# A second norm from sums collected with the output tiles, and four weight units tile by tile

## The chip, the cores and the metric

The kernel runs on one core of a Trainium2 chip. The core has a matrix engine (TensorE, PE in the profile; its weight loads are PEld), a vector engine (VectorE, DVE), an activation engine (ScalarE, ACT), a general engine (GpSimd, POOL) and queues that issue transfers (SyncE, SP). The metric is the time of one execution on the device in microseconds; of several executions the median is taken.

## The reference

Two transformer blocks run one after the other on 512 tokens of width 1024, in float32. The change is in block b, whose three sublayers have one frame:

```python
def sublayer(h, i, fn, resid_w):
    u = rms_norm(h, norm_pre[l, i]) * (1.0 + scale) + shift
    return h + resid_w * gate * rms_norm(fn(u), norm_post[l, i])

h = sublayer(h, 0, swiglu 1, 0.5)
h = sublayer(h, 1, token_mixer, 1.0)
h = sublayer(h, 2, swiglu 2, 0.5)
```

So the output of each sublayer is normed, scaled and added to the stream h, and the next sublayer starts with the norm of the new h. With x the old stream, y the scaled output and r the reciprocal root of the output's mean square, the new stream is x + r y, and the sum of its squares over the width is the sum of x x, plus 2 r times the sum of x y, plus r r times the sum of y y.

## The kernel before, in words

Everything lies transposed: 128 partitions of the width by 512 tokens, 8 such tiles for a stream of width 1024. Every product of a weight and an activation is made from two parts of each (hi and lo), as three matmuls (`three_passes`, L311). The weights come as one long sequence of units of 128x1024 that SP loads into a ring of four raw buffers. For each unit ScalarE writes the hi part (`act_split`, L283), then GpSimd the lo part (`pool_split`, L295); each runs three units ahead of TensorE (LOOKAHEAD), and a buffer of the split ring is free again when TensorE has used the unit that lay in it four units before. Each engine has its program in order; the waits between them are on counters, written out by hand.

Two places matter. Between block b's first feed forward (stage b.ffn1.down) and its mixer's projection (b.in.fm), and between the mixer's output projection (b.out) and the second feed forward (b.ffn2.up), stands the same chain. Each of the eight output tiles lands in one of PSUM's banks 0 to 3; ScalarE squares it (`act_square`, L1048), VectorE keeps the scaled tile y (`dve_keep_output`, L1097) and adds the square into a running sum `ssq` (`dve_into_ssq`, L1039). A tile of b.ffn1.down is three units long, a tile of b.out is one unit. TensorE sums `ssq` over the partitions ahead of the end (`pe_sums_ahead`, L338), in b.out between the sixth and the seventh of the last unit's eight pieces, and the last square after it. Then come a root, a reciprocal, the diagonal of the result and a matmul with ones that spreads it over the partitions (`pe_rows`, L370). VectorE scales each y by it and adds it to x, GpSimd makes three of the eight additions (`dve_add_normed` L1106, `pool_add_normed` L1124). For the second norm ScalarE squares the eight new x, TensorE sums them with eight matmuls, and root, reciprocal, diagonal and rows follow a second time (`act_rstd_again` L407, `pe_mean_square_again` L356). At last x is scaled and split into hi and lo tiles, `hs` (`dve_normed_to_hs` L477, `act_hs` L512, `pool_hs_odd` L504), and TensorE starts on the next stage's first two units together, tile by tile as `hs` comes (`pe_first_pair`, L534). Small matmuls that compute nothing (`pe_hold`, L331) fill TensorE's waits.

In b.ffn2 some of the feed forward's tiles are made by a scheme of seven products for eight (`pe_seven`, L738). It needs combinations of `hs` that VectorE makes in the first two tiles of the stage (`dve_before_seven`, L931, beginning with `h_sum`, L937).

Of the kernel before, what the change touches and what calls it, by code (L numbers as in the profile page):

```python
# [15 lines left out]
P = 128  # L16
T = 512
# [90 lines left out]
class Kernel:  # L108
# [26 lines left out]
    def place_tiles(self):  # L135
# [17 lines left out]
        (self.y1,), _ = place(start, ("y_over_hs", [P, KD, T], F32))  # L153
        (self.a_s,), behind = place(region + 128, ("ffn_act", [P, 2, KF, T], F32R))
# [165 lines left out]
    LATE = ("a.ffn1", "a.in", "a.ffn2")  # L320
    POOL_TILES = (1, 3, 5)
# [15 lines left out]

    def pe_sums_ahead(self, n):  # L338
# [16 lines left out]

    def pe_mean_square_again(self, n):  # L356

        nc, sem, to, at = self.nc, self.sem, self.to, self.at
        for j in range(KD):
            nc.tensor.wait_ge(sem("x_squared"), at("x_squared", n, j))  # L360
            nc.tensor.matmul(self.ps[:, 0, :], self.ones[:, :], self.tmp[:, j % 4, :], start=j == 0,  # L361
                             stop=j == KD - 1).then_inc(sem("x_summed"), to("x_summed", n, j))
        self.pe_hold(3)
        nc.tensor.wait_ge(sem("rs"), at("rs", n))
        for b in range(TB):
            mm = nc.tensor.matmul(self.ps[:, 1, b:b + 1], self.sq[:, 1, b * P:(b + 1) * P], self.ones[:, 0:1], start=True,
                                  stop=True)
        mm.then_inc(sem("mean_square"), to("mean_square", n))
# [38 lines left out]
    def act_rstd_again(self, n):  # L407
        nc, sem, to, at = self.nc, self.sem, self.to, self.at
        for j in range(KD):
            self.x_ready(nc.scalar, n, j)  # L410
            if j >= 4:
                nc.scalar.wait_ge(sem("x_summed"), at("x_summed", n, j - 4))
            nc.scalar.activation(self.tmp[:, j % 4, :], self.x[:, j, :], ACT.Square).then_inc(
                sem("x_squared"), to("x_squared", n, j))
        nc.scalar.wait_ge(sem("x_summed"), at("x_summed", n, KD - 1))
# [3018 lines left out]
```

## Time and profile before

| | us |
|---|---|
| median of 3 runs | 2643.36 (2643.19 to 2644.25) |
| profiled execution, its own time | 2641.46 |
| span of the profiled execution | 2640.1 |
| TensorE busy in the span | 2562.8 (97%) |
| VectorE / ScalarE / GpSimd busy | 1003.6 / 968.7 / 1276.1 |
| mean granted TensorE clock | 0.997 |

The span runs from the first to the last instruction of one profiled execution; busy time of an engine counts its own instructions. A line number such as L315 is that of the kernel printed above, and a line in a helper stands for all its callers. TensorE's busy time includes the matmuls that fill its waits.

### The profile page before, as it was taken

Reading aid. Unit: us, or ns where it says so; the run is one execution under the profiler, and the core shown is the slowest. Engines: PE = TensorE matmul, PEld = TensorE weight load, DVE = VectorE, ACT = ScalarE, POOL = GpSimd, SP = SyncE. Lnnn points to the kernel's source line nnn. Section 1 sums busy time; section 2 is a strip of 40 time slices with the busy share of each in tenths; the row PEclk is TensorE's granted clock in tenths of the full one; section 3 lists DMA queues with packets and bytes.
Section 4 is the critical chain, followed back from the end, with each engine's and each line's share of the span. In section 5 each row is a group of like instructions: output and inputs, shape, how many; then the busy total and the mean of one; then the engine's idle time right before and its main releaser. Section 6 shows DMA issues by size and latency. Waiting matters only on the chain.

```text
span 2640.1 us, 31573 instructions
## 1 busy us (share of the span) xinstructions
PE 2562.8 (97%) x12622; PEld 2096.9 (79%) x12622; DVE 1003.6 (38%) x1654; ACT 968.7 (37%) x1586; POOL 1276.1 (48%) x638
## 2 busy tenths in 40 slices
PE   8999999998999999999999999999998899999998
PEld 7888888867667888888887888887876688799886
DVE  4222111186885113444313455213037522674112
ACT  4223221316775223322223222223257633455221
POOL 4444445546885444444444544454444444334453
PEclk9999999999999999999999999999999999999999
DMA  4222323412001323455432555332320133123231
GB/s 166 96 96 88 105 79 107 136 57 80 1 1 52 109 96 96 140 181 186 147 98 71 180 190 180 121 96 64 104 80 7 40 96 96 56 96 120 92 96 60
DMA packets 87346, 261.59 MB, mean 99 GB/s; under 512 B 10528, under 2 KB 11808, under 8 KB 87200
## 3 DMA queue, kind: packets, MB, share of 16 engines
q1 hardware_dynamic: 83888, 255.46, 29.9%
q10 hardware_dynamic: 3312, 4.12, 0.5%
q8 instruction: 100, 1.64, 0.3%
q14 instruction: 46, 0.38, 0.0%
HBM read 257.44 MB, written 2.10 MB: 98 GB/s over the span
## 4 chain that ended last, share of the span: by engine, by line
PE 85%; DVE 6%; ACT 4%; issue 2%; POOL 2%; DMA 0%; SPq 0%; ACTq 0%; DVEq 0%
PE ps L315 75%; PE ps L734 4%; POOL prob L2153 1%; ACT prob L2097 1%; PE ps L361 1%; PE ps L327 1%; PE ps L1328 1%; PE ps L1410 1%; DVE att_lo L1628 0%; PE ps L1912 0%; PE ps L2517 0%; ACT split_ring L293 0%; PE ps L1335 0%; PE ps L374 0%; DVE turned L2198 0%
## 5 line engine op out<-in xcount | busy, mean ns | idle before, releaser
L302 POOL TENSOR_TENSOR split_ring<-raw_ring,split_ring 128x1024 fp32r<-128x1024 f32 x396 | 985.3, 2492 | 1069.9 <-ACT split_ring L293 1069.8
L315 PE MATMUL ps<-hs,split_ring 128*128 128x512 f32 x5568 | 1279.6, 391 | 13.7 <-DVE hs L430 9.1
L315 PEld LDWEIGHTS ps<-hs,split_ring 128*128 128x128 f32 x5568 | 1043.2, 188 | 234.6 <-POOL split_ring L302 10.7
L293 ACT ACTIVATE split_ring<-raw_ring 128x1024 fp32r<-128x1024 f32 x396 | 415.4, 1051 | 408.9 <-PE ps L315 393.5
L315 PE MATMUL ps<-ffn_act,split_ring 128*128 128x512 f32 x2112 | 480.3, 389 | 0.0
L315 PEld LDWEIGHTS ps<-ffn_act,split_ring 128*128 128x128 f32 x2112 | 396.2, 188 | 82.2
L645 ACT ACTIVATE ffn_act<-tmp 128x512 fp32r<-128x512 f32 x78 | 49.3, 632 | 344.2 <-DVE tmp L691 344.2
L2153 POOL TENSOR_SCALAR prob<-prob,small 128x512 f32<-128x512 f32 (+3 forms) x128 | 139.4, 1107 | 23.4 <-DVE small L2191 23.4
L315 PE MATMUL ps<-split_ring,hs 128*128 128x512 f32 (+1 forms) x480 | 102.2, 373 | 0.0
L315 PEld LDWEIGHTS ps<-split_ring,hs 128*128 128x128 f32 x480 | 85.3, 188 | 15.8 <-issue 1.0
L1085 DVE SCALAR_TENSOR_TENSOR x<-ps,x 128x512 f32<-128x512 f32 x24 | 16.6, 691 | 210.9 <-PE ps L315 210.9
L687 DVE TENSOR_TENSOR tmp<-ps,sq 128x512 f32<-128x512 f32 x44 | 30.4, 691 | 173.1 <-PE ps L315 173.1
L691 DVE TENSOR_TENSOR tmp<-ps,tmp 128x512 f32<-128x512 f32 x34 | 23.5, 690 | 185.8 <-PE ps L315 185.8
L1101 DVE TENSOR_SCALAR y_over_hs<-ps,coef 128x512 f32<-128x512 f32 x16 | 12.0, 751 | 215.8 <-ACT sq L1052 215.8
L642 ACT ACTIVATE tmp<-tmp 128x512 f32<-128x512 f32 x44 | 27.8, 632 | 128.0 <-DVE tmp L676 128.0
L696 DVE TENSOR_TENSOR ffn_act<-tmp,ffn_act 128x512 fp32r<-128x512 f32 x78 | 62.0, 796 | 29.6 <-ACT ffn_act L645 29.6
L2097 ACT ACTIVATE prob<-ps,small 128x512 f32<-128x512 f32 (+3 forms) x128 | 65.8, 531 | 8.4 <-DVE small L2171 8.0
L676 DVE TENSOR_TENSOR tmp<-ps,sq 128x512 f32<-128x512 f32 x44 | 30.4, 691 | 97.6 <-PE ps L315 88.0
L2860 DVE TENSOR_TENSOR tmp<-tmp,ps 128x512 f32<-128x512 f32 x26 | 17.4, 686 | 131.1 <-PE ps L315 130.0
L734 PE MATMUL ps<-t_hi,split_ring 128*128 128x256 f32 x320 | 60.9, 283 | 1.2 <-DVE split_ring L970 1.2
L1912 PE MATMUL ps<-ident,prob 128*128 128x128 f32 x320 | 49.8, 278 | 7.3 <-POOL prob L2153 6.6
L642 ACT ACTIVATE tmp<-ps 128x512 f32<-128x512 f32 x34 | 20.3, 598 | 95.4 <-PE ps L315 95.4
(391 smaller groups left out, 2990.6 us busy)
## 6 DMA issues: line engine op xcount, KB each, us to landing
raw_ring<-in_wstream SPq DMA_DIRECT2D x380, 512.0 KB, 3.5
ada_w<-in_w_ada SPq DMA_DIRECT2D x96, 256.0 KB, 3.8
raw_ring<-in_wstream SPq DMA_DIRECT2D x32, 384.0 KB, 3.0
sq<-in_w_ada SPq DMA_DIRECT2D x48, 256.0 KB, 3.6
x<-in_x_t SPq DMA_DIRECT2D x4, 512.0 KB, 6.5
decay<-in_decay ACTq DMA_DIRECT2D x8, 256.0 KB, 2.7
out_t<-x SPq DMA_DIRECT2D x8, 256.0 KB, 2.0
raw_ring<-in_wstream SPq DMA_DIRECT2D x4, 304.0 KB, 2.8
```

The costliest lines, as they stand in the source:

```text
L293: nc.scalar.activation(self.split[:, s, 0, :], self.raw[:, s, :], ACT.Copy).then_inc(self.sem("unit_hi"), 1)
L302: nc.gpsimd.tensor_tensor(self.split[:, s, 1, :], self.raw[:, s, :], self.split[:, s, 0, :].bitcast(F32), ALU.subtract).then_inc(self.sem( ...
L315: mm = self.nc.tensor.matmul(out, lhs, rhs, start=first and j == 0, stop=last and j == 2)
L642: nc.scalar.activation(self.tmp[:, f, :], gate, ACT.Silu).then_inc(sem("silu"), to("silu", pre, t, f))
L645: nc.scalar.activation(self.a_s[:, 0, 2 * t + f, :], self.tmp[:, 2 + f, :], ACT.Copy).then_inc(sem("act_hi"), to("act_hi", pre, t, f))
L676: nc.vector.tensor_tensor(self.tmp[:, f, :], self.ps[:, u, :], self.rs, ALU.mult).then_inc(sem("gate_scaled"), to("gate_scaled", pre, t, f))
L687: nc.vector.tensor_tensor(up, self.ps[:, u, :], self.rs, ALU.mult).then_inc(sem("up_scaled"), to("up_scaled", pre, t, f))
L696: nc.vector.tensor_tensor(self.a_s[:, 1, 2 * t + f, :], self.tmp[:, 2 + f, :], self.a_s[:, 0, 2 * t + f, :].bitcast(F32), ALU.subtract).th ...
L734: mm = self.nc.tensor.matmul(out, w, x[:, k, :], start=opens and k == 0 and i == 0, stop=k == 3 and i == 2, skip_group_check=True)
L1912: mm = nc.tensor.transpose(bank[:, j * P:(j + 1) * P], self.prob_n[:, kind, col:col + P], self.ident[:, :])
L2097: e = nc.scalar.activation(self.prob_n[:, kind, dst:dst + n], self.ps[:, i, col:col + n], ACT.Exp, bias=self.small[:, k:k + 1], scale=-1.0 ...
L2153: s = nc.gpsimd.tensor_scalar(x, x, self.small[:, 16 + k:17 + k], None, ALU.mult)
```

## The change

It acts in block b, at the two places named.

- With each output tile j more is collected. ScalarE squares the tile a second time, scaled (y y), and squares the next tile of x (x x). VectorE multiplies the tile, scaled, with x (x y). VectorE adds x y and y y to running sums, GpSimd adds x x. There is one buffer for the newest y y and one for the newest x y, so the square of tile j waits until that of tile j - 1 is added.
- `pe_sums_ahead` sums three running sums in place of one, and waits for all three.
- At the end TensorE makes four sets of column sums. VectorE works out the second mean square with five operations on 128x4, and the two roots and their diagonals follow each other before most of y is scaled. The eight squares, the eight matmuls and the copy of the second norm are gone.
- VectorE scales y, adds it to x and makes the input of `hs` tile by tile in one loop (`dve_joint_norm`); GpSimd alternates its additions with its lo parts (`pool_joint_norm`).
- TensorE starts the next stage with four units in place of two, tile by tile (`pe_first_four_normed`). The fourth unit is split earlier, between the roots, and the stage's own loop leaves it out.
- In b.ffn2 `h_sum` is made before the first tile's product in place of after it.

The parts of the diff that the steps below speak of:

```diff
+    def pe_joint_sums(self, n):
+        nc.tensor.wait_ge(sem("squared"), at("squared", n, KD - 1))
+        self.pe_column_set(self.sq[:, (KD - 1) % 2, :], 4, 0).then_inc(sem("mean_square"), to("mean_square", n))
+        nc.tensor.wait_ge(sem("x_summed"), at("x_summed", n, KD - 1))
+        self.pe_column_set(self.sums[:, 2, :], 5, 2)
+        nc.tensor.wait_ge(sem("squared"), at("squared", n, "kept", KD - 1))
+        self.pe_column_set(self.sums[:, 4, :], 5, 1)
+        nc.tensor.wait_ge(sem("ssq"), at("ssq", n, "crossed", KD - 1))
+        self.pe_column_set(self.sums[:, 3, :], 5, 0).then_inc(sem("mean_square"), to("mean_square", self.JOINT[n]))
     def pe_sums_ahead(self, n):
         nc.tensor.wait_ge(sem("ssq"), at("ssq", n, KD - 2))
+        if n in self.JOINT:
+            self.pe_column_set(self.ssq, 4, 0, True)
+            nc.tensor.wait_ge(sem("ssq"), at("ssq", n, "kept", KD - 2))
+            self.pe_column_set(self.sums[:, 0, :], 5, 0, True)
+            self.pe_column_set(self.sums[:, 1, :], 5, 1)
+            return
...
+    def act_joint_roots(self, post):
+        nc.scalar.wait_ge(sem("mean_square"), at("mean_square", post))
+        self.act_root(post, self.ps[:, 4, 0:4], self.tiny[:, 0:4])
+        self.act_split(self.first_unit(n) + LOOKAHEAD)
+        nc.scalar.wait_ge(sem("two_roots"), at("two_roots", "square", n))
+        self.act_root(n, self.small[:, 16:20], self.small[:, 20:24])
...
+    def dve_joint_norm(self, post, y, gain, shift):
...
+        nc.vector.tensor_tensor(outer, twice, r, ALU.mult).then_inc(sem("two_roots"), to("two_roots", "outer", n))
...
+        scale_y(0)
+        scale_y(1)
+        add(0)
+        nc.vector.wait_ge(sem("root"), at("root", n))
+        nc.vector.reciprocal(outer, self.small[:, 20:24]).then_inc(sem("rstd"), to("rstd", n))
+        nc.vector.wait_ge(sem("rstd"), at("rstd", n))
+        self.dve_diagonal(n, outer, self.sq[:, 1, :])
+        nc.vector.wait_ge(sem("rstd_rows"), at("rstd_rows", n))
         for j in range(KD):
+            self.x_ready(nc.vector, n, j)
             if j >= 4:
+                lo = self.hs_lo_by(j - 4)
+                nc.vector.wait_ge(sem(lo), at(lo, n, j - 4))
+            nc.vector.scalar_tensor_tensor(self.tmp[:, j % 4, :], self.x[:, j, :], gain[:, j:j + 1], self.ps[:, 6, :],
+                                           ALU.mult, ALU.mult).then_inc(sem("scaled"), to("scaled", n, j))
+            if j + 2 < KD:
+                scale_y(j + 2)
+                add(j + 2)
+            if j not in self.POOL_TILES:
+                self.dve_hs_lo(n, j, self.tmp[:, j % 4, :], shift)
...
+    def pool_joint_stage(self, name, n, per_tile):
+        for i, (t, u, g) in enumerate(self.units(name)):
+            self.pool_split(g + LOOKAHEAD)
+            j = i // per_tile + 1
+            if i % per_tile == per_tile - 1 and j < KD:
+                nc.gpsimd.wait_ge(sem("x_squared"), at("x_squared", n, j))
+                nc.gpsimd.tensor_tensor(self.sums[:, 2, :], self.sums[:, 2, :], self.sums[:, 5, :], ALU.add).then_inc(
+                    sem("x_summed"), to("x_summed", n, j))
+        self.pool_split(self.first_unit(self.JOINT[n]) + LOOKAHEAD)
...
+    def pe_first_four_normed(self, n, g):
+        nc.tensor.wait_ge(sem("unit_lo"), g + 4)
+        for j in range(KD - 2):
+            self.pe_hs_ready(n, j)
+            for u in range(4):
+                self.three_passes(self.ps[:, u, :], slice(j * P, (j + 1) * P), self.hs[:, 0, j, :], self.hs[:, 1, j, :],
+                                  (g + u) % RING, j == 0, False)
+        self.pe_hs_ready(n, KD - 2)
+        self.pe_hs_ready(n, KD - 1)
+        for u in range(4):
+            for j in (KD - 2, KD - 1):
+                mm = self.three_passes(self.ps[:, u, :], slice(j * P, (j + 1) * P), self.hs[:, 0, j, :],
+                                       self.hs[:, 1, j, :], (g + u) % RING, False, j == KD - 1)
+            mm.then_inc(sem("unit_used"), 1)
...
+    def act_square_joint(self, coef):
+            self.act_square_output(stage, j, bank, g)
+            if j >= 2:
+                nc.scalar.wait_ge(sem("ssq"), at("ssq", n, "kept", j - 1))
+            nc.scalar.activation(self.sums[:, 4 if j > 0 else 1, :], self.ps[:, bank, :], ACT.Square,
+                                 scale=coef[:, j:j + 1]).then_inc(sem("squared"), to("squared", n, "kept", j))
+            for k in (0, 1) if j == 0 else (j + 1,):
+                if k == KD:
+                    continue
+                if k >= 2:
+                    nc.scalar.wait_ge(sem("x_summed"), at("x_summed", n, k - 1))
+                nc.scalar.activation(self.sums[:, 5 if k > 0 else 2, :], self.x[:, k, :], ACT.Square).then_inc(
+                    sem("x_squared"), to("x_squared", n, k))
...
     def dve_keep_output(self, y, coef):
+            nc.vector.wait_ge(sem("squared"), at("squared", n, j))
+            if n in self.JOINT:
+                nc.vector.wait_ge(sem("squared"), at("squared", n, "kept", j))
+                if j >= 2:
+                    nc.vector.wait_ge(sem("ssq"), at("ssq", n, "kept", j - 1))
+                nc.vector.scalar_tensor_tensor(self.sums[:, 3 if j > 0 else 0, :], self.ps[:, bank, :], coef[:, j:j + 1],
+                                               self.x[:, j, :], ALU.mult, ALU.mult).then_inc(
+                    sem("ssq"), to("ssq", n, "crossed", j))
+            nc.vector.tensor_scalar(y[:, j, :], self.ps[:, bank, :], coef[:, j:j + 1], None, ALU.mult).then_inc(
+                sem("resid"), to("resid", stage, j))
             self.dve_into_ssq(n, j)
+            if n in self.JOINT and 0 < j < KD - 1:
+                nc.vector.wait_ge(sem("ssq"), at("ssq", n, "crossed", j))
+                nc.vector.tensor_tensor(self.sums[:, 0, :], self.sums[:, 0, :], self.sums[:, 3, :], ALU.add).then_inc(
+                    sem("ssq"), to("ssq", n, "products", j))
+                nc.vector.tensor_tensor(self.sums[:, 1, :], self.sums[:, 1, :], self.sums[:, 4, :], ALU.add).then_inc(
+                    sem("ssq"), to("ssq", n, "kept", j))
...
-        self.pe_mean_square("b.post2")
-        self.pe_hold(9)
-        self.pe_rows("b.post2", 7, self.rs)
-        self.pe_hold(18)
-        self.pe_mean_square_again("b.ffn2")
-        self.pe_hold(9)
-        self.pe_rows("b.ffn2", 6, self.rs)
-        self.pe_hold(16)
+        self.pe_joint_sums("b.post2")
+        self.pe_rows("b.post2", 7, self.sq[:, 0, :])
+        self.pe_hold(14)
+        self.pe_rows("b.ffn2", 6, self.sq[:, 1, :])
+        self.pe_hold(14)
```

## Rows read from the trace of the kernel before

**Rows 1.** The page, part 4: the chain that ended last, by engine.
```profile
PE 85%; DVE 6%; ACT 4%; issue 2%; POOL 2%; DMA 0%; SPq 0%; ACTq 0%; DVEq 0%
```
**Rows 2.** Chain of waits, 1806 to 1835 us: start, length, engine, line.
```profile
1805.78 2.98 PE ps L315 x13
...
1816.68 6.46 PE ps L361 x14
...
1826.16 1.14 PE ps L374 x2
```
**Rows 3.** Timeline after b.ffn1: start, length, engine, line; idle before and its releaser.
```profile
1829.76 1.63 PE L315 MATMUL ps<-hs,split_ring 128*128 128x512 f32 x6 [0.73 <-DVE hs L501]
...
1852.32 0.69 DVE L1185 COPY p<-ps 128x512 f32<-128x512 f32 x1 [10.19 <-PE ps L315]
```
**Rows 4.** Timeline of b.out: first tile, seventh tile, sums ahead, last tile.
```profile
2216.47 0.60 ACT L1052 ACTIVATE sq<-ps 128x512 f32<-128x512 f32 x1 [5.16 <-PE ps L315]
...
2244.35 0.60 ACT L1052 ACTIVATE sq<-ps 128x512 f32<-128x512 f32 x1 [3.89 <-PE ps L315]
2244.84 1.05 ACT L293 ACTIVATE split_ring<-raw_ring 128x1024 fp32r<-128x1024 f32 x1
...
2248.24 0.95 PE L327 MATMUL ps<-ones,ssq 128*128 128x1 f32 x8
...
2250.72 0.60 ACT L1052 ACTIVATE sq<-ps 128x512 f32<-128x512 f32 x1 [4.82 <-PE ps L315]
```
**Rows 5.** Timeline before the last unit of a.ffn2.down: two column sets, then matmuls.
```profile
1424.29 0.95 PE L327 MATMUL ps<-ones,ssq 128*128 128x1 f32 x8
...
1425.99 4.37 PE L315 MATMUL ps<-ffn_act,split_ring 128*128 128x512 f32 x18
```
**Rows 6.** Timeline, 1028 to 1033 us: VectorE and GpSimd at the same time.
```profile
1028.42 1.75 DVE L430 SCALAR_TENSOR_TENSOR hs<-x,vecs,hs 128x512 fp32r<-128x512 f32 x1 [0.79 <-ACT hs L424]
...
1029.93 2.53 POOL L302 TENSOR_TENSOR split_ring<-raw_ring,split_ring 128x1024 fp32r<-128x1024 f32 x1 [0.32 <-ACT split_ring L293]
...
1030.09 2.92 DVE L1045 TENSOR_TENSOR ssq<-ssq,sq 128x512 f32<-128x512 f32 x1
```
**Rows 7.** Timeline, 2298 to 2303 us: two VectorE operations with a GpSimd one.
```profile
2298.21 1.22 DVE L942 TENSOR_TENSOR t_raw<-h_sum 128x1024 f32<-128x1024 f32 x1
2298.59 3.14 POOL L302 TENSOR_TENSOR split_ring<-raw_ring,split_ring 128x1024 fp32r<-128x1024 f32 x1 [5.64 <-ACT split_ring L293]
2299.35 3.47 DVE L944 TENSOR_TENSOR t_raw<-h_sum 128x1024 f32<-128x1024 f32 x1
```
**Rows 8.** Single lines of the kernel: durations in ns, least, median, most.
```profile
L1112 DVE TENSOR_TENSOR y_over_hs<-y_over_hs,ps x16: 676/680/689, 1812.9 to 2636.1; 128x512 f32<-128x512 f32 x16
...
L1045 DVE TENSOR_TENSOR ssq<-ssq,sq x42: 678/683/2921, 270.1 to 2611.4; 128x512 f32<-128x512 f32 x42
...
L1101 DVE TENSOR_SCALAR y_over_region<-ps,coef x8: 750/751/752, 2217.2 to 2251.4; 128x512 f32<-128x512 f32 x8
...
L484 DVE SCALAR_TENSOR_TENSOR tmp<-x,coef,ps x24: 734/738/748, 1437.0 to 2276.8; 128x512 f32<-128x512 f32 x24
...
L1064 ACT ACTIVATE tmp<-x,vecs x8: 706/708/709, 1325.1 to 1431.7; 128x512 f32<-128x512 f32 x8
...
L509 POOL TENSOR_TENSOR hs<-tmp,hs x9: 1295/1299/1306, 1440.0 to 2276.8; 128x512 fp32r<-128x512 f32 x9
```
**Rows 9.** Stretches: length, busy PE, PEld, DVE, ACT, POOL (instructions), granted clock, DMA share, GB/s.
```profile
852.00:856.00 4.00, 2.50 (x11) 2.06 (x12) 0.31 (x1) 2.89 (x4) 4.00 (x3) 1.00 0.30 81
...
2022.00:2026.00 4.00, 3.42 (x9) 2.90 (x10) 3.17 (x5) 0.48 (x2) 2.95 (x3) 0.58 0.00 0
```
**Rows 10.** Timeline of TensorE: the waits in front of those two stretches.
```profile
853.50 0.50 PE L315 MATMUL ps<-ret_hi,split_ring 128*128 128x512 f32 x1 [2.05 <-POOL split_ring L302]
...
2022.58 0.74 PE L2482 MATMUL ps<-k_hi_b,q_parts_b 128*128 128x512 f32 x1 [1.91 <-ACT prob_b L2370]
```
**Rows 11.** Timeline of b.ffn2, start of the seven products: TensorE's wait.
```profile
2320.01 0.38 PE L734 MATMUL ps<-t_hi,split_ring 128*128 128x256 f32 x1 [1.20 <-DVE split_ring L970]
```

More of the change, by code:

```diff
@@ L153, in place_tiles @@
         (self.y1,), _ = place(start, ("y_over_hs", [P, KD, T], F32))
+        (self.sums,), _ = place(start + KD * T * 4, ("sums_over_hs", [P, KD, T], F32))
         (self.a_s,), behind = place(region + 128, ("ffn_act", [P, 2, KF, T], F32R))
@@ L320 @@
     LATE = ("a.ffn1", "a.in", "a.ffn2")
+    JOINT = {"b.post1": "b.in", "b.post2": "b.ffn2"}
     POOL_TILES = (1, 3, 5)
@@ L557, in pe_ffn @@
         first, last = self.plan[pre + ".up"]["unit"], self.plan[pre + ".up"]["n"] - 1
-        if not late:
+        joint = pre in self.JOINT.values()
+        if joint:
+            self.pe_first_four_normed(pre, first)
+        elif not late:
             self.pe_first_pair_normed(pre, first)
         for t, u, g in self.units(pre + ".up"):
-            if not late and g < first + 2:
+            if not late and g < first + (4 if joint else 2):
                 continue
@@ L618, in act_ffn @@
                 self.act_seven_second(pre, t + 1, 0)
-            elif not (late and g in (first + 1, first + 2)):
+            elif not (late and g in (first + 1, first + 2)) and not (pre in self.JOINT.values() and g == first):
                 self.act_split(g + LOOKAHEAD)
@@ L1144, in pe_fm_project @@
         if not late:
-            self.pe_first_pair_normed(n, self.plan[name]["unit"])
+            self.pe_first_four_normed(n, self.plan[name]["unit"])
         for t, u, g in self.units(name):
-            if not late and t == 0 and u < 2:
+            if not late and t == 0:
                 continue
@@ L3237, in gpsimd @@
         self.pool_hs_odd("b.ffn1", tile)
-        self.pool_ffn("b.ffn1")
-        self.pool_add_normed("b.in", self.y1)
-        self.pool_hs_odd("b.in", tile)
+        self.pool_stage("b.ffn1.up")
+        self.pool_joint_stage("b.ffn1.down", "b.post1", 3)
+        self.pool_joint_norm("b.in", self.y1, tile)
         nc.gpsimd.memset(self.k_lo_b[:, :, :].bitcast(F32), 0.0).then_inc(sem("k_lo_zero"), self.to("k_lo_zero"))
-        self.pool_stage("b.in.fm")
+        self.pool_stage("b.in.fm", 1)
         for t, u, g in self.units("b.in.tm"):
@@ L3252, in gpsimd @@
         self.pool_stage("b.merge")
-        self.pool_stage("b.out")
-        self.pool_add_normed("b.ffn2", self.y2)
-        self.pool_hs_odd("b.ffn2", tile)
-        self.pool_ffn("b.ffn2")
+        self.pool_joint_stage("b.out", "b.post2", 1)
+        self.pool_joint_norm("b.ffn2", self.y2, tile)
+        self.pool_stage("b.ffn2.up", 1)
+        self.pool_stage("b.ffn2.down")
         self.pool_add_normed("b.end", self.y1)
```

125 lines of the change are left out of this document (75 added, 50 removed).

## The prediction

> **What bounds the kernel now.** I read the page's chain first: 85% of the span lies on TensorE, 6% on VectorE, 4% on ScalarE, 2% on GpSimd [rows 1]. So a microsecond is won where TensorE waits or does work that is not needed, and the chain of waits says where: between the last matmul of b.ffn1 (it ends at 1805.78 + 2.98 = 1808.76) and the first of b.in (1829.76) lie 21.0 us in which the chain runs over roots, diagonals, rows and, for 6.5 us, the eight matmuls of the second norm's squares [rows 2, 3]. After b.out the same chain stands. The second thing to read is the timeline of the stages that end in it, since the change puts more work beside them: in b.out a tile is one unit of 24 matmuls, and two units take 10.19 + 0.69 = 10.88 us, so 5.44 a tile [rows 3]; its first tile is squared at 2216.47, the seventh at 2244.35, the eighth at 2250.72, and TensorE takes up the sums ahead at 2248.0, 3.7 us after the seventh tile was ready [rows 4]. The third is who holds up whom between VectorE and GpSimd [rows 6 to 8].
>
> **That third thing decides.** GpSimd's split of 1029.93 was issued while VectorE's L430 ran, until 1030.17; it ended 2.30 us behind that. VectorE's L1045 was issued at 1030.09, inside the split, and took 2.92 us in place of 0.68: it ended at 1033.01, 0.55 us after the split's end at 1032.46 [rows 6, 8]. So an operation with two SBUF inputs runs on one of the two engines at a time, whole, and the one that has waited goes next: L942, then the split that waited for it (2298.59 to 2301.73), and L944, issued at 2299.35, only behind the split (3.47 us for what L942 does in 1.22) [rows 7]. VectorE operations with one input in PSUM are not held: L1112 keeps 676 to 689 ns over 16 instances, most of them beside GpSimd [rows 8]. The Trainium skill (GPSIMD Engine Reference, Key points) names these same cases, an SBUF interface shared with VectorE operations of two SBUF inputs, but gives contention no price; shared in proportion, the sum of b.out below would come out near the second rival, held whole as the rows show it comes out slower.
>
> **The change part by part.** E is the end of a stage's last matmul; times count from it.
>
> *From b.ffn1 to b.in.* Two more column sets ahead of the last unit: two sets and the step to the next matmul cost 1.7 to 1.9 us before [rows 5], so E comes 1.85 later. Then: square of the last tile 0.04 to 0.64, four sets at 0.93 from 0.69, to 4.4; the first diagonal is ready at 3.6 and its rows matmul waits in TensorE's queue behind the sets, 1.14 long [rows 2], VectorE sees it at 5.6. The five 128x4 operations cost 0.2 each from 4.6; one has two SBUF inputs and waits for GpSimd's split of the fourth unit, which now stands here (issued at 3.1 behind ScalarE's 1.05 [rows 4], ending at 5.9), so the square stands at 6.3. Two scaled y and one addition (0.68 each [rows 8]) end at 8.1; the second diagonal is held by GpSimd's first addition (1.3 [rows 8]) until 9.3 and ends at 9.8; rows, 11.05; scaled x (0.74), next y, addition, lo part: first `hs` at 13.8, TensorE at 13.9 in place of 21.0. From there VectorE and GpSimd alternate over the tiles; by the same rule of holding, the last two `hs` are ready at 31.9. TensorE has six tiles of 12 matmuls (10.88 / 48 = 0.227 each [rows 3], so 2.72 a tile) and 5.44 for the last two: its fourth unit ends at 37.35. Before, the fourth unit ends at 1852.28, which is 43.5 [rows 3]. Gain 6.2, less 1.85: **4.3**. Bounds: 6.8 if nothing is held; 3.3 if the clock falls in the wait of 2.7 us between the fill matmuls and the second rows, which would double that rows matmul. Removing the eight squares and eight matmuls is contained in this; the sums at each tile of b.ffn1.down are hidden, three units (15 us) against some 7 us.
>
> *In b.out*, the sums are not hidden. One tile's loop, from the start of ScalarE's scaled square (0.71 [rows 8]): x y starts on VectorE at 0.79, y at 1.46, the `ssq` addition is issued at 2.13. ScalarE's square of x ends at 1.23, GpSimd's x x addition (two SBUF inputs) runs 1.31 to 2.61, so `ssq` is held and ends at 3.16. GpSimd's split was issued meanwhile and goes next, to 3.16 + 2.30 = 5.46. The x y sum waits for it: 6.01. The y y sum follows: 6.61. The next tile's scaled square waits for that: 6.65 us a tile against TensorE's 5.44. The loop starts with tile 2 at 2228.1 (tiles 0 and 1, walked through in the same way from 2216.47), tile 6 starts at 2228.1 + 4 x 6.65 = 2254.7, and its y y sum ends at 2261.3. TensorE wants it at 2248.0, in the middle of its last unit: it stands for **13.4 us**. Behind this wait in its queue are two column sets (1.9), the last six matmuls (1.63 [rows 3]) and the whole chain to b.ffn2. What hides it: nothing, for all units that TensorE could run come later in its order. The ring's splits stay ahead (the last of b.out ends at 2240, used at 2244).
>
> The clock: before a wait of 1.91 us it was 1.00, in the stretch after it 0.58, that is 1.2 GHz for most of it; after a wait of 2.05 us elsewhere it stayed at 1.00 [rows 9, 10]. After 13 us of waiting I take the six matmuls at half clock, 1.0 us more; at 1.00 it would be none. The Trainium skill (TensorE: Matmul & The Clock Gate, Part 1) makes idleness the default low state and activity what releases it; by it the 1.0 is certain, by the shorter row it is open.
>
> So b.out's E moves from 2250.68 to 2261.4 + 1.9 + 2.6 = 2265.9. The fourth unit of b.ffn2 then ends 37.35 later plus about 0.5 for a clock not yet back (bounds 0 and 2), 2303.7; before, 2250.68 + 43.5 = 2294.2. Loss **9.5**.
>
> *After the four units.* They all free their buffers in the last 5.4 us, so the fifth unit is split late: from the first release a copy (0.5), the split (1.05 [rows 4]) and GpSimd (some 2.4, 2.30 behind a release [rows 6]) take 4.1 us with their hand-overs, the last pieces of the other three units 18 x 0.227 = 4.1: nothing in b.in. In b.ffn2 VectorE's `h_sum`, moved ahead, holds GpSimd's split and the first product: 0.6. It then reaches the combinations up to 2.4 us later against TensorE; they end with a wait of 1.20 now [rows 11], so between 0 and 2.4, nearer the middle as VectorE has little slack in between: 1.0.
>
> **Sum.** -4.3 + 9.5 + 0.6 + 1.0 = +6.8. The profiled execution took 2641.46; it would take 2648.3. The median of the runs before, 2643.36, is 1.9 above it, so 2650.2; I say **2650**. Its own range: low, 13.4 us of wait but the clock full throughout, no later cost and 5 won first, +3; high, slow column sets (1.5), 2 of clock, 2.4 of combinations, 3.3 won first, +12: 2646 to 2656.
>
> **The rivals.**
> *VectorE's additions go as a run* (faster). If VectorE kept the port between its `ssq` and its two sums, the loop would be 3.16 + 2 x 0.61 = 4.4 us, under 5.44, and tile 6's sums would come about a microsecond late. Then both places gain: -4.3 for each, +0.9 of wait, +1.1 behind: about -7 to -9, 2635. It decides from the point where the loop falls under 5.44. Against it: L944 behind the split, though issued 0.08 before L942 ended [rows 7].
> *The hold is softer* (about the same or a little faster). If GpSimd's short addition doesn't hold `ssq`, the loop is near 5.5 and does not fall behind, but the y y sum still ends about 3 us after TensorE wants it: 3.2 + 0.9 in b.out, 4.3 to 6 won at each place: -3 to -5, 2640. For it: nothing shows this addition, in place, beside VectorE; against it: L1045, same shape, held [rows 6].
> *The four units don't overlap as meant*: if GpSimd's and VectorE's turns go worse than I walked through, the gain of each transition is 2 less: 2654, within the first range.
>
> **How the numbers follow.** A measurement of this kernel tells 0.2%, 5.3 us, from no change: faster is under 2638.1, slower over 2648.6. Forecast 0.78 (with the third rival), faster rival 0.12, softer hold 0.10. Of the forecast about 0.58 lies over 2648.6 and 0.20 between. The softer hold gives 0.07 same, 0.03 faster. Faster 0.15, same 0.27, slower 0.58. The range reaches from 2637, which takes in most of the softer hold and the edge of the faster rival, to 2656; about 0.15 is left out.
>
> **What the profile of the changed kernel would show.** Right: in b.out the y y sums end 6.6 to 6.7 us apart; a wait of TensorE for VectorE's sums of over 10 us in the column sets before the last six matmuls, and a clock of 0.5 behind it; 37 us, and not 43.5, from E to the fourth unit's end in b.in; VectorE operations of 2 to 3 us wherever they start inside one of GpSimd's. Wrong: sums 5.44 us apart and no such wait (a rival), or a wait for splits in its place.

## The result and the profile after

| | before | after |
|---|---|---|
| median | 2643.28 (4 runs, 2642.09 to 2644.25) | 2657.1 (4 runs, 2655.15 to 2658.54) |
| ratio to before | | 1.0052, 95% interval 1.0035 to 1.0069 |
| profiled execution / its span | 2641.46 / 2640.1 | 2655.15 / 2653.8 |
| mean granted clock | 0.997 | 0.991 |

The kernel became slower, as forecast, but by 13.8 us where the sum said 6.8; 2657.1 lies 1.1 us above the upper end of the range. The table gives the stretches between fixed points of TensorE's program, each read from the two timelines, with the prediction's own terms beside them. E is the end of a stage's last matmul, `hs` the next stage's first matmul.

| stretch | before | after | difference | predicted |
|---|---|---|---|---|
| b.ffn1, `hs` to E | 369.27 | 371.05 | +1.8 | +1.85 |
| E to the fourth unit's end in b.in | 43.57 | 37.40 | -6.2 | -6.2 |
| b.out, first square to E | 34.21 | 50.77 | +16.6 | +15.2 |
| E to `hs` of b.ffn2 | 21.00 | 17.28 | -3.7 | -7.1 |
| from there to the combinations | 48.33 | 51.90 | +3.6 | +3.1 |
| sum of the five | | | +12.0 | +6.9 |
| the rest of the span, unchanged code | | | +1.7 | 0 |

So the first place gained 4.4 where 4.3 was forecast, and the second lost 16.4, not 11.1. The chain of the changed kernel has moved to VectorE against [rows 1]:

```profile
PE 83%; DVE 8%; ACT 4%; issue 2%; POOL 1%; DMA 0%; SPq 0%; ACTq 0%; DVEq 0%
```

*First place.* The timeline after b.ffn1 (start, length, engine, line; idle before and its releaser), against [rows 2, 3]. The last line is VectorE's copy of the fourth unit, which starts with that unit's end, in place of 1852.32:

```profile
1815.01 2.82 PE L344 MATMUL ps<-ones,sums_over_hs 128*128 128x1 f32 x24
...
1827.25 2.98 PE L316 MATMUL ps<-hs,split_ring 128*128 128x512 f32 x12 [1.39 <-DVE hs L594]
...
1850.81 0.69 DVE L1336 COPY p<-ps 128x512 f32<-128x512 f32 x1 [2.03 <-PE ps L316]
```

*b.out.* One tile's loop, the fifth tile's, behind the first square of the stage, against [rows 4]:

```profile
2213.73 0.60 ACT L1169 ACTIVATE sq<-ps 128x512 f32<-128x512 f32 x1 [5.16 <-PE ps L316]
...
2238.48 0.69 ACT L1197 ACTIVATE sums_over_hs<-ps,coef 128x512 f32<-128x512 f32 x1 [3.96 <-DVE sums_over_hs L1252]
...
2239.77 1.29 POOL L509 TENSOR_TENSOR sums_over_hs<-sums_over_hs 128x512 f32<-128x512 f32 x1 [2.47 <-ACT sums_over_hs L1204]
...
2240.70 0.92 DVE L1162 TENSOR_TENSOR ssq<-ssq,sq 128x512 f32<-128x512 f32 x1
2241.03 2.88 POOL L303 TENSOR_TENSOR split_ring<-raw_ring,split_ring 128x1024 fp32r<-128x1024 f32 x1
2241.53 2.92 DVE L1250 TENSOR_TENSOR sums_over_hs<-sums_over_hs 128x512 f32<-128x512 f32 x1
2244.38 0.68 DVE L1252 TENSOR_TENSOR sums_over_hs<-sums_over_hs 128x512 f32<-128x512 f32 x1
2245.09 0.69 ACT L1197 ACTIVATE sums_over_hs<-ps,coef 128x512 f32<-128x512 f32 x1 [3.97 <-DVE sums_over_hs L1252]
```

The scaled square starts at 2238.48, the next at 2245.09: 6.61 us a tile (the last additions of the third to the seventh tile end 6.49 to 6.61 apart; 6.65 predicted). The `ssq` addition (L1162) is held by GpSimd's addition, GpSimd's split (L303) takes the next turn, and the x y addition (L1250), issued 0.5 behind it, lasts 2.92 us in place of 0.68. The end of the stage, TensorE's lines and the last y y addition:

```profile
2254.74 1.87 PE L344 MATMUL ps<-ones,ssq 128*128 128x1 f32 x8 [9.09 <-DVE ssq L1162]
2257.43 0.68 DVE L1252 TENSOR_TENSOR sums_over_hs<-sums_over_hs 128x512 f32<-128x512 f32 x1
...
2258.16 3.57 PE L344 MATMUL ps<-ones,sums_over_hs 128*128 128x1 f32 x16 [1.55 <-DVE sums_over_hs L1252]
...
2261.59 2.91 PE L316 MATMUL ps<-mix_b,split_ring 128*128 128x512 f32 x6
...
2265.19 1.86 PE L344 MATMUL ps<-ones,sq 128*128 128x1 f32 x8 [0.69 <-ACT sq L1169]
...
2266.91 5.26 PE L344 MATMUL ps<-ones,sums_over_hs 128*128 128x1 f32 x24
...
2272.03 2.05 PE L388 MATMUL ps<-sq,ones 128*128 128x512 f32 x2
...
2281.78 2.99 PE L316 MATMUL ps<-hs,split_ring 128*128 128x512 f32 x12 [1.39 <-DVE hs L594]
```

TensorE came to the sums at 2245.66 and had the last of them at 2258.11; the column set of `ssq` stands in between. The lengths are new: 1.87 for a set of eight (0.95 in [rows 4]), 2.91 for six matmuls (1.63 in [rows 3]), 5.26 for three sets. The stretches of the changed kernel (length; busy us of PE, PEld, DVE, ACT, POOL with instructions; granted clock; DMA share; GB/s) say why:

```profile
2246.00:2250.00 4.00, 0.00 (x0) 0.00 (x0) 4.00 (x4) 1.73 (x3) 3.62 (x2) 0.82 0.25 100
2250.00:2254.00 4.00, 0.00 (x0) 0.00 (x0) 3.08 (x5) 2.15 (x3) 1.53 (x2) 0.50 0.42 131
...
2270.00:2274.00 4.00, 4.00 (x14) 2.78 (x14) 0.81 (x5) 0.30 (x1) 0.72 (x1) 0.50 0.49 135
2274.00:2278.00 4.00, 2.80 (x16) 1.93 (x15) 3.52 (x5) 0.00 (x0) 1.64 (x1) 0.77 0.00 0
```

The clock fell in the wait, and it did not come back with the work: it was 0.50, which is 1.2 GHz, until about 2276, some 21 us from the first column set on, and E, the four sets, a root and the first rows all lie in that time. With the wait itself it was low for some 27 us. In b.ffn2, against [rows 11]:

```profile
2299.46 4.63 DVE L1054 TENSOR_TENSOR h_sum<-hs 128x1024 f32<-128x1024 f32 x4
...
2306.51 22.01 PE L316 MATMUL ps<-hs,split_ring 128*128 128x512 f32 x96 [1.23 <-POOL split_ring L303]
...
2329.12 3.11 PE L849 MATMUL ps<-hs,split_ring 128*128 128x256 f32 x24 [0.60 <-POOL split_ring L1013]
...
2333.68 0.39 PE L849 MATMUL ps<-t_hi,split_ring 128*128 128x256 f32 x1 [1.46 <-DVE split_ring L1087]
```

### The profile page after: what moved, and what is told of

It is laid out like the page before. It is cut to its first block, busy times and chain, and to the rows that moved or that the text cites. A ratio compares the mean times of both kernels' runs of the same rounds, so it can differ in the third digit from the quotient of the medians.

```text
span 2653.8 us, 31624 instructions
## 1 busy us (share of the span) xinstructions
PE 2563.5 (97%) x12600; PEld 2102.2 (79%) x12600; DVE 1067.1 (40%) x1704; ACT 974.6 (37%) x1600; POOL 1294.7 (49%) x652
## 4 chain that ended last, share of the span: by engine, by line
PE 83%; DVE 8%; ACT 4%; issue 2%; POOL 1%; DMA 0%; SPq 0%; ACTq 0%; DVEq 0%
PE ps L316 73%; PE ps L849 4%; ACT prob L2248 1%; POOL prob L2304 1%; PE ps L344 1%; DVE sums_over_hs L1250 1%; PE ps L2063 1%; PE ps L1479 1%; PE ps L1561 1%; ACT split_ring L294 0%; DVE att_lo L1779 0%; PE ps L329 0%; PE ps L2668 0%; PE ps L1486 0%; PE ps L388 0%
## 5 line engine op out<-in xcount | busy, mean ns | idle before, releaser
L303 POOL TENSOR_TENSOR split_ring<-raw_ring,split_ring 128x1024 fp32r<-128x1024 f32 x396 | 986.4, 2495 | 1040.8 <-ACT split_ring L294 1040.8
L316 PE MATMUL ps<-hs,split_ring 128*128 128x512 f32 x5568 | 1282.0, 391 | 16.6 <-DVE hs L523 8.9
L1221 DVE SCALAR_TENSOR_TENSOR x<-ps,x 128x512 f32<-128x512 f32 x24 | 16.6, 691 | 211.0 <-PE ps L316 211.0
```

The costliest lines, as they stand in the source:

```text
L303: nc.gpsimd.tensor_tensor(self.split[:, s, 1, :], self.raw[:, s, :], self.split[:, s, 0, :].bitcast(F32), ALU.subtract).then_inc(self.sem( ...
L316: mm = self.nc.tensor.matmul(out, lhs, rhs, start=first and j == 0, stop=last and j == 2)
```

## The experiments

The theory after the result: two operations that use two SBUF operands never run on VectorE and GpSimd together, which makes the loop and the wait; half clock behind the wait makes the rest. The rivals are that the single buffers set the loop, that the clock is a side effect off the path, and that other parts of the change lose. Each time is a median of five runs or more except one that is named; "before" is the kernel before on the same chip (2643.0 to 2643.1 in the three sets of runs).

**One place at a time.** `JOINT` holds one of the two places; the other has its old lines.

```diff
-    JOINT = {"b.post1": "b.in", "b.post2": "b.ffn2"}
+    JOINT = {"b.post1": "b.in"}        # first kernel;  {"b.post2": "b.ffn2"} in the second
```

> The change at the first place alone (b.ffn1 to b.in); b.out and b.ffn2 as in the kernel before. Theory: the first place gains, the second loses. In the trace of the changed kernel the fourth unit ends 37.4 us behind the stage's last matmul in place of 43.5, with 1.8 us for the two more column sets ahead of it: 4 to 6 us won, 2643.3 - 5 = 2638. The clock fell once in the changed kernel at 1432 us, in code that is the same in both; if that is brought about by the change it costs 2.9 us here too, 2641. Rival (the change loses at both places, by turns of VectorE and GpSimd): 2645 or more.

> The change at the second place alone (b.out to b.ffn2); b.ffn1 to b.in as in the kernel before. Theory: the whole loss is here. From the first square of b.out to the combinations of b.ffn2 the changed kernel takes 16.4 us more: 2643.3 + 16.4 = 2659.7. By the prediction's own terms (clock back to full soon after the wait) it would be 2643.3 + 11.1 = 2654.4. If the loss was only partly here and the rest came from the drift of the two places together: under 2652.

Measured: 2640.4 (ratio 0.9989, 0.998 to 0.9998) and 2659.45 (1.0064, 1.0051 to 1.0077). So the first place gains 2.6 by the medians and 4.4 by its own stretches in the trace (E 1.8 later, `hs` 7.1 earlier behind E, the fourth unit 1.0 later behind `hs`); the interval holds both. The second loses all of it, 16.4, and by its stretches 16.6. The prediction's 2654.4 for the second place alone is out.

**The wait filled.** Matmuls that compute nothing stand ahead of the two waits of b.out.

```diff
     def pe_sums_ahead(self, n):
...
+        if n == "b.post2":
+            self.pe_hold(74, 6)
         nc.tensor.wait_ge(sem("ssq"), at("ssq", n, KD - 2))
         if n in self.JOINT:
             self.pe_column_set(self.ssq, 4, 0, True)
+            if n == "b.post2":
+                self.pe_hold(18, 6)
```

> The changed kernel, with 74 matmuls that compute nothing ahead of TensorE's wait for the seventh tile's sum in b.out and 18 between the first and the next column set, into a bank that is free there: the wait stays as long, the clock should stay. Theory (the wait itself is the predicted 10 to 13 us; what came on top of the prediction is half clock from the wait to the second rows): column sets 0.95 in place of 1.87, six matmuls 1.63 in place of 2.91, four sets behind the last unit 3.7 in place of 7.1, rows 1.1 in place of 2.05: 5 to 6 us less than the changed kernel, 2652. Rival (the clock costs nothing on the path, VectorE and GpSimd set it): no change, 2657.

Measured: 2652.3 (1.0034, 1.0021 to 1.0048), 4.8 under the changed kernel, though the sums come no earlier (the last of them 44.4 us behind the first square in both). The six matmuls take 1.65 again, and from E to `hs` it is 14.9 us in place of 17.28. So half clock behind the wait lay on the path and cost about 5 us at least. It is not quite gone: the stretches show two shorter falls, of some 3 us from 2258 and some 7 us from 2268 on, and in the first of them the 18 fill matmuls run 1.2 us beyond the last sum.

```profile
2263.18 1.65 PE L316 MATMUL ps<-mix_b,split_ring 128*128 128x512 f32 x6
```

```profile
2258.00:2262.00 4.00, 4.00 (x24) 3.02 (x22) 2.28 (x2) 0.00 (x0) 1.12 (x1) 0.58 0.38 128
...
2270.00:2274.00 4.00, 4.00 (x14) 2.16 (x14) 2.85 (x9) 0.30 (x1) 1.32 (x2) 0.50 0.37 131
```

**The sums in PSUM.** Each running sum of b.out lies in a PSUM bank; only its last addition writes to SBUF. The single buffers stay.

```diff
...
-                nc.vector.tensor_tensor(self.sums[:, 0, :], self.sums[:, 0, :], self.sums[:, 3, :], ALU.add).then_inc(
+                src, dst = self.running(n, j, 6, self.sums[:, 0, :])
+                nc.vector.tensor_tensor(dst, src, self.sums[:, 3, :], ALU.add).then_inc(
...
```

`running` gives bank 6 as source and target, and `sums[:, 0]` as target of the last addition; y y and the squares do the same with banks 7 and 4.

> The changed kernel, in b.out with the three running sums in PSUM banks 4, 6 and 7 (the last addition of each writes to SBUF, where TensorE reads it): VectorE's additions then have one input in PSUM, and the same single buffers stand between ScalarE, VectorE and GpSimd. Theory (two-input SBUF operations of VectorE and GpSimd run one at a time): additions 0.7 us each beside GpSimd's splits, a tile's loop 4.5 to 5 us, so the sums keep up with TensorE's 5.44; the wait of 9.1 + 1.6 us goes to 0.5 or less and the clock stays; the second place gains 4 and gives back 2 in b.ffn2. 2643.3 - 5 - 2 = 2636, or 2639 if the clock falls at 1432 again. Rival (the single buffers, or the number of instructions, set the loop): still 6 to 6.6 us a tile, 2650 to 2657.

Measured: 2643.9 (1.0005, 0.9996 to 1.0014), no different from the kernel before and 13.2 under the changed one. The first half of the expectation held. VectorE's groups in b.out (line, names, shapes, count; busy us, mean ns; idle time before), first of the changed kernel, then of this one:

```profile
L1250 DVE TENSOR_TENSOR sums_over_hs<-sums_over_hs 128x512 f32<-128x512 f32 x5 | 14.5, 2894 | 0.0
L1162 DVE TENSOR_TENSOR ssq<-ssq,sq 128x512 f32<-128x512 f32 x5 | 4.5, 905 | 0.0
...
L1252 DVE TENSOR_TENSOR sums_over_hs<-sums_over_hs 128x512 f32<-128x512 f32 x5 | 3.4, 678 | 0.0
```

```profile
L1258 DVE TENSOR_TENSOR ps<-ps,sums_over_hs 128x512 f32<-128x512 f32 x4 | 2.8, 690 | 0.0
```

With the same buffers and the same number of instructions the three additions went from 2.89, 0.91 and 0.68 us to 0.69 each (the other two as the one shown), beside the same splits; a tile takes 5.44 and TensorE waits for no sum. This settles the loop: it is the two SBUF operands. The Trainium skill (SBUF — State Buffer, Terms) calls the port pair that VectorE and GpSimd share an exclusive lock for the whole instruction and not a split of bandwidth; the loop of 6.6 us and these rows agree. Who goes next decides the loop, and the lines of b.out show it: the engine that has waited.

The second half failed: 2636 was expected, 2639 with a fall of the clock at 1432, which this profile has. The clock fell in b.out all the same, without a wait. Timeline and stretches of TensorE:

```profile
2249.51 0.95 PE L344 MATMUL ps<-ones,ssq 128*128 128x1 f32 x8
2250.32 1.93 PE L344 MATMUL ps<-ones,sums_over_hs 128*128 128x1 f32 x16
2252.10 1.94 PE L316 MATMUL ps<-mix_b,split_ring 128*128 128x512 f32 x6
...
2256.45 5.26 PE L344 MATMUL ps<-ones,sums_over_hs 128*128 128x1 f32 x24
```

```profile
2250.00:2252.00 2.00, 2.00 (x21) 2.00 (x20) 0.20 (x1) 0.00 (x0) 1.05 (x1) 1.00 0.00 0
2252.00:2254.00 2.00, 2.00 (x9) 1.14 (x8) 0.00 (x0) 0.00 (x0) 0.00 (x0) 0.81 0.82 238
2254.00:2256.00 2.00, 1.31 (x7) 1.27 (x7) 0.55 (x1) 1.18 (x2) 0.00 (x0) 0.50 0.06 25
```

TensorE was busy throughout by the profile, with three column sets in a row and six matmuls, and fell to half clock within 2252 to 2254. At the first place the same three sets stand in a row, with 18 matmuls behind them. There the clock fell too in this profile, in those 18 matmuls, which take 5.96 us where [rows 5] shows 4.37:

```profile
1809.22 5.96 PE L316 MATMUL ps<-ffn_act,split_ring 128*128 128x512 f32 x18
```

It did so in three of the seven profiles with three sets in a row at that place, and not in the other four.

**Two buffers.** The newest x y and y y alternate between two buffers; sums stay in SBUF.

```diff
...
-            if j >= 2:
-                nc.scalar.wait_ge(sem("ssq"), at("ssq", n, "kept", j - 1))
-            nc.scalar.activation(self.sums[:, 4 if j > 0 else 1, :], self.ps[:, bank, :], ACT.Square,
+            if j >= 3:
+                nc.scalar.wait_ge(sem("ssq"), at("ssq", n, "kept", j - 2))
+            nc.scalar.activation(self.sums[:, (4, 7)[j % 2 == 0] if j > 0 else 1, :], self.ps[:, bank, :], ACT.Square,
...
```

> The changed kernel with two buffers in turn for the newest x y and the newest y y, so that the square of tile j waits for the sums of tile j - 2; the additions stay in SBUF. Theory (one SBUF operation at a time on the two engines): the additions of a tile need 3 x 0.68 + 1.29 + 2.35 = 5.7 us of the two engines' common time, still over TensorE's 5.44: VectorE's additions are still 1.3 to 3 us long beside GpSimd, and the seventh tile's sums come 1 to 4 us late: 2645 to 2650. Rival (the hand-over of the single buffer alone makes the loop of 6.60): additions 0.7 us long, tiles 5.44 apart, no wait; the time of the kernel with the sums in PSUM, 2644 or less.

Measured: 2653.9 (1.0044, 1.0031 to 1.0056). The buffers are not it: a tile still takes 6.44 us. The size I expected was wrong too, since the engines' common time is not filled. One tile:

```profile
2241.92 0.73 DVE L1242 SCALAR_TENSOR_TENSOR sums_over_hs<-ps,coef,x 128x512 f32<-128x512 f32 x1
...
2243.31 1.75 POOL L509 TENSOR_TENSOR sums_over_hs<-sums_over_hs 128x512 f32<-128x512 f32 x1 [1.87 <-ACT sums_over_hs L1204]
2243.83 1.78 DVE L1250 TENSOR_TENSOR sums_over_hs<-sums_over_hs 128x512 f32<-128x512 f32 x1
...
2245.02 2.87 POOL L303 TENSOR_TENSOR split_ring<-raw_ring,split_ring 128x1024 fp32r<-128x1024 f32 x1
2245.53 2.91 DVE L1252 TENSOR_TENSOR sums_over_hs<-sums_over_hs 128x512 f32<-128x512 f32 x1
2248.36 0.74 DVE L1242 SCALAR_TENSOR_TENSOR sums_over_hs<-ps,coef,x 128x512 f32<-128x512 f32 x1
```

VectorE goes through its five operations in order. In 1.3 us of x y and y nobody holds the operands, and GpSimd has nothing to do, since its next input comes from ScalarE behind VectorE; then each of two additions waits for one GpSimd operation (1.78, 2.91). What counts here is the order, not the sum of the times. Of the 3.9 us that this kernel gains by its stretches on the changed one, 2.5 lie between E and `hs` (14.8 in place of 17.28), where the clock was back at full between 2266 and 2268.

**A pair in place of four units**, on top of the first place alone.

```diff
-            self.pe_first_four_normed(n, self.plan[name]["unit"])
+            self.pe_first_pair_normed(n, self.plan[name]["unit"])
         for t, u, g in self.units(name):
-            if not late and t == 0:
+            if not late and t == 0 and u < 2:
```

> The change at the first place alone, but b.in starts with two units tile by tile in place of four (units three and four follow whole). Theory (the gain hangs on the four units, since the last two parts of hs come only 31.5 us behind the stage's last matmul): behind them the pair's last pieces, 2.7 us, and two whole units, 10.9 us: the fourth unit ends at 45 in place of 37.4, 2640.4 + 7.7 = 2648. Rival (the gain is that the second norm's squares and matmuls are gone): no more than 2 us over 2640.4.

Measured: 2647.0 (1.0017, 1.0008 to 1.0026), 6.6 over the kernel with four units; the stretch from `hs` to the fourth unit is 6.7 longer. TensorE's line from the sixth tile of `hs` on, and VectorE's copy of the fourth unit:

```profile
1843.58 18.70 PE L316 MATMUL ps<-hs,split_ring 128*128 128x512 f32 x80 [1.77 <-POOL hs L525]
...
1859.15 0.69 DVE L1359 COPY p<-ps 128x512 f32<-128x512 f32 x1 [10.21 <-PE ps L316]
```

Without the four units the first place loses 4 us: TensorE runs out of work between the tiles of `hs` (1.77 us of wait for GpSimd in the first line, 5.2 in the three waits of this kind). The whole gain hangs on them.

**`h_sum` back behind the first product**, on top of the sums in PSUM.

```diff
-            if pre in SEVEN and t == 0 and u == 0:
-                self.dve_before_seven(pre, -4)
...
-        if step == -4:
+        if step == -3:
```

> The kernel with the sums in PSUM, and h_sum at its old place behind the first product of b.ffn2. Theory: the fifth unit's split is no longer held (its wait of 1.21 goes), the combinations come 1 us later at most: 2643.9 - 1 = 2643, between 2642 and 2644. Rival (h_sum's place is worth nothing, or the old place delays the combinations by as much): 2644 to 2645.

Measured: 2648.5 (1.0021, 1.0012 to 1.003), 4.6 slower than with it ahead; I had expected 1 faster. GpSimd's splits, `h_sum`, and TensorE's wait for a split of the seven products:

```profile
2290.72 8.62 POOL L303 TENSOR_TENSOR split_ring<-raw_ring,split_ring 128x1024 fp32r<-128x1024 f32 x3 [6.36 <-ACT split_ring L294]
...
2293.62 9.07 DVE L1050 TENSOR_TENSOR h_sum<-hs 128x1024 f32<-128x1024 f32 x4
...
2321.75 0.55 PE L847 MATMUL ps<-hs,split_ring 128*128 128x256 f32 x1 [6.45 <-POOL split_ring L1011]
```

Its four operations take turns with three splits and last 9.1 us in place of 4.6; the seven products start behind a wait of 6.45, and their first 24 matmuls take 4.53 in place of 3.10, at half clock. The fifth unit's wait of 1.2 does go, at a far higher price. So the move of `h_sum`, which the prediction booked as a loss of 0.6, is worth 4.6 by the medians and 4.8 by the stretch from `hs` to the combinations.

**Column sets apart.** Two kernels. Both ask whether the clock, which fell behind three sets in a row, holds when the sets stand apart; both part them at the first place too. The first stands on the one just shown ("the last run" of its text), so it has `h_sum` behind the product; it also takes the sum of x x in b.out from the first place's second mean square. The second stands on the sums in PSUM, with `h_sum` ahead, and the places of the sets are all that it changes; "the last run" of its text is the first of these two.

```diff
...
             for j in range(KD):
-                if name == "b.out" and t == 1 and u == 3 and j == KD - 2:
-                    self.pe_sums_ahead("b.post2")                  # three sets
+                if name == "b.out" and t == 1 and u == 3 and j >= KD - 2:
+                    self.pe_sums_ahead("b.post2", j - KD + 2)      # one set; the third behind the last matmul
...
```

> The kernel of the last run with two things more. In b.out x x is not collected: the sum of x x is the second mean square that the first place worked out, kept in four columns; GpSimd's additions, ScalarE's squares of x and one column set go. And the column sets stand one at a time: ahead of the last two pieces of the last unit, and one in the wait for the last square. [...] The second place then gives E + 0.95 and 36.7 to the fourth unit in place of 43.5: -4 to -6 there, -5 at the first place: 2634 to 2637. [...]

> The kernel with the sums in PSUM, and the column sets apart from each other as in the last run, but x x still collected in b.out and its column set still behind the last unit: it alone changes where the sets stand. Theory (three sets in a row drop the clock, without a wait): sets of 0.95 behind b.out's last unit in place of 1.8; from that unit's end to the fourth unit of b.ffn2 37.4 to 38.5 in place of 40.8; E 0.9 earlier: 2643.9 - 4 = 2640. Rival (the number of sets, not their place, or the taken-away work of GpSimd): no change, 2644.

Measured: 2642.2 (0.9997, 0.9988 to 1.0006) and 2637.3 (0.9982, 0.9973 to 0.999). In the first, E comes 0.9 later than before and `hs` 13.8 behind it (21.0 before, 17.3 with three sets in a row), and the late combinations take 8.4 back; so it missed its 2634 to 2637. The second shows the sets alone:

```profile
2250.53 0.95 PE L344 MATMUL ps<-ones,sums_over_hs 128*128 128x1 f32 x8
...
2252.96 1.05 PE L344 MATMUL ps<-ones,sq 128*128 128x1 f32 x8
2253.88 2.83 PE L344 MATMUL ps<-ones,sums_over_hs 128*128 128x1 f32 x24
2256.56 2.06 PE L396 MATMUL ps<-sq,ones 128*128 128x512 f32 x2
```

The sets behind the last unit take 1.05 and 2.83 in place of 1.86 and 5.26. The clock falls only behind them, in the rows (2.06), when the path waits for VectorE anyway. The medians of the kernels with three sets in a row and with the sets apart differ by 6.6; their profiles differ by 6.0, of which 4.4 lie between the first square of b.out and `hs`. At the first place these two profiles show no gain in sum: E comes 1.6 earlier, without the fall in the 18 matmuls, and a longer fall in the sets behind it makes `hs` 1.7 later behind E (15.6 in place of 13.85). In the four profiles with the sets apart the clock held at both places through the sets and matmuls ahead of E.

**The best of it.** The first of the two kernels above ("the last run") with `h_sum` ahead again; and the same with 11 matmuls that compute nothing in a wait of code that the change does not touch (its text starts from the one without them).

```diff
+        self.pe_hold(11, 0)                  # second kernel only
         self.pe_mean_square("a.final")
```

> The kernel of the last run (sums in PSUM, x x not collected in b.out, column sets apart), with h_sum again ahead of the first product of b.ffn2, as in the changed kernel. Theory: behind the first product h_sum's four operations alternate with three splits of GpSimd (9.1 us in place of 4.6) and the combinations come 4.8 us later, more than the 1.2 us that the fifth unit's split costs: 2642.2 - 4.8 = 2637.4, under the kernel before by 5 to 6. Rival (the place of h_sum is not what cost the 8.4 us): 2641 to 2643.

> The kernel of the first run of this call, with 11 matmuls that compute nothing in TensorE's wait of 1.45 us behind a.ffn2, in code that the change does not touch. Theory: the clock's fall at 1432 us, in seven of nine profiles of kernels that are the same there, is the chance of that wait, and costs 2 us on average; filled, it stays away: 1 to 3 us under the first run of this call, about 2635.5, and the spread shrinks. Rival (the fall comes from elsewhere): the same time.

Measured: 2636.3 (0.9976, 0.9967 to 0.9984) and 2634.8 (0.997, 0.9959 to 0.9982). Both beat the kernel before and the changed one; the second by 8.2 and 22 us. Of the 8.2, 1.5 by the medians come from filling a wait that the kernel before has too, and the times of the two kernels overlap. So the idea of the change holds, worth 6.7 us with these mends; what cost the time at the second place were additions in SBUF beside GpSimd and the half clock behind the wait and the column sets.

**The kernel before, again**, profiled once.

> The kernel before, profiled a second time. Theory: the stretches of unchanged code between the two places differ by 1 to 3 us from execution to execution, with falls of the clock of some 4 us that come and go at the same few waits (852, 1432, 2020, 2072, 2100 us); the second profile shows another choice of them. Rival (they belong to the change): the clock falls at the same three places as in the first profile, 2020, 2072 and 2632.

Measured: 2643.13 in that one execution. The clock fell near 2024 and 2076, as in the first profile, not at 2632, and at 1434 instead: another choice of waits, as expected, in part. From a.ffn2's E to b.ffn1 it took 9.93 where the first profile has 9.12. The stretch 1434 to 1438, here and in the kernel with 11 matmuls in that wait; in the first profile of before it was at 1.00:

```profile
1434.00:1438.00 4.00, 4.00 (x23) 3.17 (x23) 2.13 (x7) 0.49 (x2) 0.00 (x0) 0.57 0.00 0
```

```profile
1434.00:1438.00 4.00, 3.42 (x21) 2.20 (x21) 2.54 (x8) 0.49 (x2) 0.00 (x0) 1.00 0.00 0
```

In 11 of the 13 profiles in which that wait is not filled the clock fell at 1432 to 1440; the profile that the prediction rests on is one of the two others. The Trainium skill (TensorE: Matmul & The Clock Gate, Part 1) has the gate watched by a monitor that runs free of the kernel's start, so that its switching point differs from run to run; these profiles agree.

## Why the prediction was right in sign and wrong in size

- *First place, -4.3.* Right in its total (-4.4) and in its parts: `hs` 13.84 behind E (13.9 predicted), the fourth unit at 37.4 (37.35). By the medians alone the gain is 2.6. The four units that run while `hs` comes carry it: with a pair it is a loss of 4. The clock fell in this place too (0.81 and 0.77 in the two stretches of 4 us from 1816 on), but in matmuls that nothing waits for.
- *The loop of b.out, 6.65 us a tile, wait of 13.4.* Right: 6.6, and 12.5 from TensorE's arrival to the last sum (the prediction let TensorE arrive at 2248.0, where [rows 4] has 2248.24). Turns of whole operations, with GpSimd next after `ssq`, are what the trace shows; sums in PSUM do away with loop and wait.
- *The clock behind the wait, 1.0 for six matmuls and about 0.5 later: this term failed.* The mechanism was there and its size was not: it cost 6.2 in place of 1.5. From TensorE's taking up the last sums (2258.16) to E it was 6.34 us, where 3.5 was booked at full clock and 4.5 with the 1.0; from E to `hs` it was 17.28, where 13.9 was booked and nothing for the clock. The fall in [rows 9] is over within its stretch of 4 us, with long matmuls behind the wait. Here column sets and waits follow, and the clock stayed at half for some 21 us from the first of them on. The filled wait gives 4.8 of it back. Even the upper end of the range, with 1.5 for slow column sets and 2 for the clock later, held only 4.5 for it.
- *The four column sets behind E* were priced at 0.93 each in both places. At half clock they took 1.75, which is 3.2 of the 6.2 above; the price held at the first place (3.6 in all, up to the rows) and not at the second (6.8).
- *After the four units, 0.6 and 1.0.* 2.6 in the trace: 1.23 of wait for the fifth unit's split, 0.60 for a split of the seven products and 0.26 more at the combinations (1.46 in place of 1.20), with the rest in between. That is 1.0 more than booked, and that `h_sum` at its old place would cost 4.8 more I did not see. In b.in, where nothing was booked, the two units behind the fourth take 11.29 in place of 10.88; this 0.4 is in the rest of the span.
- *The reference point.* 1.7 us of the difference between the two profiles lies in unchanged code. The profile of before had no fall of the clock at 1432, where nearly all others have one.
- *The rivals.* Additions as a run are out by L1250's 2.92 us. A softer hold is out by L1162's 0.92 us: `ssq` ends 0.56 behind the end of GpSimd's addition. The third (four units worth 2 less) is out by the 37.4 us.

Working it together: 6.9 as predicted, 4.7 of clock beyond the 1.5 booked, 1.0 more after the four units, 0.5 less of wait, and 1.7 in the rest of the span make 13.8. Without the 4.7 the time would have been inside the range.

## What to carry to other kernels

Where VectorE keeps running sums beside a busy GpSimd, keep them in PSUM until the last addition: an operation with one operand in PSUM is not held, and a loop of 6.6 us became one that keeps up with 5.44. Price a wait of TensorE with what comes behind it: in [rows 9] the clock was back within 4 us, with long matmuls behind the wait; here, with single column sums and more waits behind it, it stayed at half and cost 6 us on top of a wait of 12.5. Matmuls that compute nothing in the wait gave 4.8 of it back. Where there was no wait, one sum at a time between matmuls gave 4.4 at the second place and nothing at the first in the one pair of profiles that differs by this alone. Before a difference is booked on a single profile, see which of its neighbouring waits dropped the clock in that execution.

## What the runs showed of the hardware that was not expected

- In b.out the granted clock fell to half without any wait, behind three column sets in a row and a few matmuls (sums in PSUM, 2252; both profiles of this kind), and did not when three matmuls stood between the sets (2248 to 2256 in the kernel with the sets apart). At the first place, with 18 matmuls behind the three sets, it fell in three of seven profiles. Only three matmuls between the sets, and six at the first place, were tried.
- Half clock lasted some 21 us while TensorE was mostly busy with column sets and short rows (2255 to 2276), and in the kernel with the wait filled it fell twice, for some 3 and some 7 us.
- GpSimd's own operations are longer when they have to wait for VectorE: its split 2.87 in place of 2.44, its addition 1.74 in place of 1.29.
- Falls of some 3 to 7 us at the same few waits (852, 1432, 2020, 2072, 2100 us) come and go between executions of the same code; the unchanged stretches of the profiles differ by up to 5 us in sum.
